# Delta rule: sums of squares taken inside the convolution stage, and the output norm's gating moved ahead of its exponentials

## The chip, the cores and the metric

The kernel runs on one core of a Trainium2 chip. The metric is the device time of one execution in microseconds. Rows come from one profiled execution; the other times are runs without a profile.

## What is computed

The reference is one inference step of two layers of a hybrid decoder for 512 prompt tokens and 8 requests of 8 sample tokens (576 tokens in all), with width 1024. The change lies in the second layer's gated delta rule, which has 8 heads of width 128:

```python
qkv, new_conv = causal_conv(qkv, conv_buf, lp['gdn_conv_w'], None)
qkv = jax.nn.silu(qkv).reshape(bsz, t, 3, GDN_HEADS, GDN_HEAD_DIM)
q = l2norm(qkv[:, :, 0]) * (GDN_HEAD_DIM ** -0.5)
k = l2norm(qkv[:, :, 1])
v = qkv[:, :, 2]
...
o, new_gdn = gated_delta(q, k, v, g, beta, s0, chunk)
o = rmsnorm(o, lp['gdn_norm_w']) * jax.nn.silu(z)
```

`l2norm(x)` is `x * rsqrt(sum(x*x) + 1e-6)` over the 128 channels of a head; `rmsnorm(o, w)` is `o * rsqrt(mean(o*o) + 1e-6) * w` over the same 128 channels.

## The kernel before

A program has five engines with a queue each: TensorE (PE, matmuls), ScalarE (ACT), VectorE (DVE), GpSimd (POOL) and SyncE (SP, which issues DMAs). The kernel is a row of stages. `stage` (L90) opens a block in which each engine has a program of its own, in order; the programs meet only at counted semaphores. Behind each stage all engines meet at a barrier (L94, L97), so a stage lasts until its slowest engine is done.

Activations lie with channels on the 128 partitions and the 576 tokens along the free axis. All weights stream through a ring of three chunks (`fill_ring`, L228, SP's queue); ACT makes the high part of each chunk (`split_high`, L249, the cast on L259) and POOL the low part (`split_low`, L263, the subtraction on L271), and a product is three matmuls (`split_products`, L406, the matmul on L411). `K.mm` counts finished units of work of PE.

The delta rule (`gdn`, L2543) works on its 8 heads in two groups of four (the loop over `p`, L2557). For each group these stages follow one another:

1. `project_conv` (L743): the input projection of 12 tiles of 128 channels (4 heads of queries, 4 of keys, 4 of values), a unit `u` each, with the causal convolution and the Silu. A unit is 48 matmuls of 288 columns (two halves of the tokens by 8 slices of the input by 3 products). PE puts unit `u` into two of the eight PSUM banks, in turn over four pairs; from unit 4 on it waits until ACT has copied out the unit of four before (L773). ACT waits for unit `u` on `K.mm` (L785), copies it in four pieces to a two-deep buffer `XC` (L791 to L794), and then makes the Silu of unit `u - 1` (L778), which waits for that unit's convolution on DVE (L806 to L828). In front of each even unit stands the cast of the next chunk.
2. `gdn_l2norm` (L2721), which calls `norm_over_partitions` (L2666) for the 8 tiles of queries and keys: ACT squares a tile (L2701), PE sums it over the partitions by a product with a matrix of ones (L2694, L2695, in full float32, so that each is issued as two matmuls), ACT takes the logarithm of four tiles at once out of PSUM (L2703, L2704); this is done twice, as four tiles of 512 tokens fill four banks and the fifth holds the 64 sample tokens of each. Then come four exponentials of two tiles each (L2708), which make rsqrt, and DVE multiplies each tile in place (L2724). Beside this PE turns the kept rows of the convolution (L837), DVE copies them to `rows` (L2715) and SP stores them (L845, L846).
3. `gdn_pair` (L2745), twice: the delta rule itself for two heads.
4. `gdn_norm` (L2728): the same norm for the 4 output tiles, through `norm_over_partitions` too. DVE multiplies each tile by its rsqrt (L2735), waits for itself, and multiplies by the norm weight and by `K.YT`, which holds silu(z) (L2738).

`project_conv` is also used in the first layer (L899), where no norm of this kind follows.

Of the kernel before, what the change touches and what calls it, by code (L numbers as in the profile page):

```python
# [88 lines left out]
@contextmanager  # L89
def stage(nc, *names):  # L90

    at = nc.next_id()
    sems = [nc.alloc_semaphore(f"{name}_{at}") for name in names]
    with nc.Block(no_gpsimd_drain=True) as block:  # L94
        yield (block, *sems)
    nc.clear_and_free_semaphores(sems)
    nc.all_engine_barrier()  # L97
# [642 lines left out]
    return last  # L740


def project_conv(nc, K, name, first, n_ch, HW, bias, SX, keep, work):  # L743


    NHIST = NB * (CONVK - 1)
# [4 lines left out]
    CO = work[:, XW:XW + 2 * TOK].rearrange("p (s n) -> p s n", s=2)  # L751
    before = K.end[first - 1] if first else 0
    last_chunk = first + n_ch // 2 - 1
    with stage(nc, f"{name}_raw", f"{name}_kept", f"{name}_tap", f"{name}_conv",
               f"{name}_silu", f"{name}_zero") as (block, raw_ready, kept, tap, conv_done, silu_done, zeroed):
        @block.sync
        def _(sp):
            fill_ring(K, sp, last_chunk + RING)
# [20 lines left out]

        @block.scalar  # L780
        def _(act):
            for u in range(n_ch):
                if u % 2 == 0:
                    split_high(K, act, first + u // 2 + 1)
                act.wait_ge(K.mm, before + u + 1)  # L785
                if u >= 2:
                    act.wait_ge(conv_done, u - 1)
                    act.wait_ge(kept, u - 1)
                s = XC[:, u % 2, PW:].rearrange("p (b s) -> p b s", b=NB)
                b = 2 * (u % 4)  # L790
                act.copy(XC[:, u % 2, CONVK - 1:CONVK - 1 + HALF], K.PS[:, b, 0:HALF]).then_inc(raw_ready, 1)  # L791
                act.copy(XC[:, u % 2, CONVK - 1 + HALF:PW], K.PS[:, b + 1, 0:SEQ - HALF]).then_inc(raw_ready, 1)
                act.copy(s[:, :, CONVK - 1:], K.PS[:, b + 1, SEQ - HALF:HALF].rearrange("p (b s) -> p b s", b=NB)).then_inc(raw_ready, 1)
                act.copy(s[:, :, 0:CONVK - 1], HW[:, u, 0:NHIST].rearrange("p (b s) -> p b s", b=NB)).then_inc(raw_ready, 1)  # L794
                if u >= 1:
                    silu(act, u - 1)
            silu(act, n_ch - 1)

        @block.vector
# [1743 lines left out]
def gdn(nc, K):  # L2543

    with ExitStack() as ctx:
        def sb(name, shape):
            return ctx.enter_context(nc.sbuf_tensor(name, shape, F32))

        C = Ctx()
        C.beta, C.gcum, C.dl, C.beg, C.g = (sb(f"g_{n}", [P, TT, GH]) for n in ("beta", "gc", "dl", "beg", "g"))  # L2550
        C.nw = sb("g_nw", [P, 1])
        HW = sb("g_HW", [P, 2, 12, NB * (CONVK - 1) + CONVK])
        rows = K.X[:, 0:1536]
        gdn_scalars(nc, K, K.at["ba"], C, HW)
        high = K.YT[:, 8:16, :].rearrange("p k n -> p (k n)")
        HH = GH // 2
        for p in range(2):  # L2557
            with ExitStack() as c2:
                SX = c2.enter_context(nc.sbuf_tensor(f"g_SX{p}", [P, 3 * HH, TP], F32))
                cols = gdn_cols(p)  # L2560
                with ExitStack() as c3:
                    keep = c3.enter_context(nc.sbuf_tensor(f"g_keep{p}", [P, 12, 27], F32))
                    project_conv(nc, K, f"gconv{p}", K.at["gconv"] + 6 * p, 12, HW[:, p], False, SX, keep, high)
                    gdn_l2norm(nc, K, SX, high, 2 * HH, HH, (keep, rows, cols))
# [101 lines left out]
def norm_over_partitions(nc, K, tiles, high, scale, apply, conv=None):  # L2666


    N = len(tiles)
    RS = high[:, 0:N * TOK].rearrange("p (s n) -> p s n", s=N)  # L2670
    with stage(nc, "squared", "summed", "logged", "rs_ready", "used", "kept_turned", "kept_out") as (
            block, squared, summed, logged, rs_ready, used, kept_turned, kept_out):
        if conv:
            keep, rows, cols = conv

            @block.sync
            def _(sp):
                sp.wait_ge(kept_out, 3)
                store_conv_state(K, sp, rows, K.o_gdn_conv_p[0], K.o_gdn_conv_s[0], cols)
        else:  # L2680
            @block.sync
            def _(sp):
                sp.wait_ge(K.state_out, 16 * K.n_state_out)

        @block.tensor
        def _(pe):
            if conv:
                turn_kept(K, pe, keep, 12).then_inc(kept_turned, 1)
            for i in range(N):
                pe.wait_ge(squared, i + 1)  # L2690
                if i == 4:
                    pe.wait_ge(logged, 2)
                c = i % 4
                pe.matmul(K.PS[:, c, :], K.ones[:], RS[:, i, 0:SEQ], start=True, stop=True)  # L2694
                pe.matmul(K.PS[:, 4, c * TS:(c + 1) * TS], K.ones[:], RS[:, i, SEQ:TOK], start=True, stop=True).then_inc(summed, 1)  # L2695

        @block.scalar
        def _(act):
            for b in range(0, N, 4):
                for i in range(b, b + 4):  # L2700
                    act.activation(RS[:, i, :], tiles[i], ACT.Square).then_inc(squared, 1)  # L2701
                act.wait_ge(summed, b + 4)
                act.activation(RS[:, b:b + 4, 0:SEQ], K.PS[:, 0:4, :], ACT.Ln, scale=scale, bias=K.eps[:]).then_inc(logged, 1)  # L2703
                act.activation(RS[:, b:b + 4, SEQ:TOK], K.PS[:, 4, 0:4 * TS].rearrange("p (s n) -> p s n", s=4), ACT.Ln,  # L2704
                               scale=scale, bias=K.eps[:]).then_inc(logged, 1)
            for i in range(0, N, 2):
                act.wait_ge(logged, 2 * (i // 4 + 1))
                act.activation(RS[:, i:i + 2, :], RS[:, i:i + 2, :], ACT.Exp, scale=-0.5).then_inc(rs_ready, 1)  # L2708

        @block.vector  # L2710
        def _(dve):
            if conv:
                dve.wait_ge(kept_turned, 1)
                for i in range(3):
                    dve.tensor_copy(rows[0:27, 512 * i:512 * (i + 1)], K.PS[0:27, 5 + i, :]).then_inc(kept_out, 1)  # L2715
            for i in range(N):
                dve.wait_ge(rs_ready, i // 2 + 1)
                apply(dve, i, RS[:, i, :]).then_inc(used, 1)


def gdn_l2norm(nc, K, SX, high, n, n_q, conv):  # L2721

    tiles = [SX[:, i, 0:TOK] for i in range(n)]
    norm_over_partitions(nc, K, tiles, high, 1.0, lambda dve, i, rs: dve.scalar_tensor_tensor(  # L2724
        tiles[i], tiles[i], P ** -0.5 if i < n_q else 1.0, rs, ALU.mult, ALU.mult), conv)


def gdn_norm(nc, K, C, SX, high, n, h0):  # L2728

    tiles = [SX[:, i, 0:TOK] for i in range(n)]  # L2730
    with ExitStack() as ctx:
        link = ctx.enter_context(nc.semaphore(f"norm_link{h0}"))

        def apply(dve, i, rs):
            dve.tensor_tensor(tiles[i], tiles[i], rs, ALU.mult).then_inc(link, 1)  # L2735
            dve.wait_ge(link, i + 1)
            y = K.YT[:, h0 + i, 0:TOK]
            return dve.scalar_tensor_tensor(y, tiles[i], C.nw[:, 0:1], y, ALU.mult, ALU.mult)  # L2738
        norm_over_partitions(nc, K, tiles, high, 1.0 / P, apply)
# [920 lines left out]
```

## Time and profile before

| | |
|---|---|
| median of 3 runs | 3141.55 us (3140.38 to 3143.14) |
| profiled execution, time | 3145.86 us |
| its span, first to last instruction | 3144.1 us |
| PE busy | 2689.2 us (86%) |
| DVE busy | 1297.9 us (41%) |
| ACT busy | 924.6 us (29%) |
| POOL busy | 900.1 us (29%) |
| mean granted TensorE clock | 0.907 of 2.4 GHz |

Busy times are shares of the whole span; what one stage is bound by is read in that stage alone. A row of a timeline gives the start in us, the duration, the engine, the source line, the operation, what it writes and reads with the shape, how many instructions were merged, and in brackets how long the engine was idle before it and what released it. "PEq L97" and the like is the barrier between two stages.

### The profile page before, as it was taken

What the parts mean: (1) busy time and instruction counts of PE and PEld (TensorE: products, weight loads), DVE (VectorE), ACT (ScalarE), POOL (GpSimd) and SP (SyncE); (2) the same over time, 40 slices, a digit from 0 to 9 for tenths busy, and PEclk for the clock granted to TensorE, in tenths of its full rate; (3) what the DMA queues carried; (4) which work ended last, traced back from release to release, by engine and by line L of the source; (5) the groups of instructions that cost most, each with busy time, mean ns of one, the idle gap of its engine ahead of it and who ended that gap; (6) DMA issues with size and microseconds to landing.
All of it is one profiled execution on the core that took longest, in us unless ns stands there. A gap on an engine that the chain in (4) does not pass through costs nothing. (4 is left out here: it accounts for less than half of the span.)

```text
span 3144.1 us, 47114 instructions
## 1 busy us (share of the span) xinstructions
PE 2689.2 (86%) x19631; PEld 2414.0 (77%) x19631; DVE 1297.9 (41%) x2561; ACT 924.6 (29%) x1629; POOL 900.1 (29%) x447
## 2 busy tenths in 40 slices
PE   6766578989797999997878986988998878799998
PEld 5734278855596999996757875777998668799997
DVE  5665231167624322233564456443102642522224
ACT  4211122056334211124342234222223543511212
POOL 2231022123235333334223322332321004533331
PEclk9866789999898999998888988888999999899999
DMA  4100225545021222222210011101222072122221
GB/s 154 57 1 24 57 90 92 136 146 217 9 68 41 94 81 81 82 80 72 70 58 15 17 55 56 29 10 61 84 86 96 1 202 91 56 91 83 81 81 57
DMA packets 217826, 232.93 MB, mean 74 GB/s; under 512 B 41036, under 2 KB 186924, under 8 KB 217006
## 3 DMA queue, kind: packets, MB, share of 16 engines
q1 hardware_dynamic: 207086, 225.47, 23.6%
q10 hardware_dynamic: 10528, 4.44, 0.6%
q8 instruction: 156, 2.56, 0.4%
q14 instruction: 56, 0.46, 0.0%
HBM read 207.93 MB, written 48.35 MB: 82 GB/s over the span
## 5 line engine op out<-in xcount | busy, mean ns | idle before, releaser
L271 POOL TENSOR_TENSOR WRr<-WR,WH 128x2048 fp32r<-128x2048 f32 (+3 forms) x98 | 442.8, 4519 | 843.3 <-ACT WH L259 843.3
L2099 PE MATMUL PS<-HHr,WRr 128*128 128x288 f32 x1152 | 344.2, 299 | 0.0
L411 PE MATMUL PS<-HHr,WH 128*128 128x288 f32 (+1 forms) x928 | 277.7, 299 | 49.5 <-PEq L97 49.5
L411 PE MATMUL PS<-YTr,WRr 128*128 128x288 f32 x1024 | 304.1, 297 | 0.0
L259 ACT CAST WH<-WR 128x2048 fp32r<-128x2048 f32 (+3 forms) x98 | 180.5, 1841 | 363.5 <-DMA WR<-in_mlp_w 191.0
L411 PE MATMUL PS<-YTr,lt_WX 128*128 128x288 f32 x1408 | 281.7, 295 | 0.0
L411 PE MATMUL PS<-HTr,WH 128*128 128x288 f32 (+1 forms) x928 | 277.1, 299 | 0.0
L411 PE MATMUL PS<-HHr,WRr 128*128 128x288 f32 (+1 forms) x928 | 277.1, 299 | 0.0
L411 PE MATMUL PS<-WH,HHr 128*128 128x256 f32 (+3 forms) x760 | 220.0, 290 | 21.3 <-PEq L97 21.3
L2099 PE MATMUL PS<-HHr,WH 128*128 128x288 f32 x768 | 228.9, 298 | 9.3 <-POOL HTr L2087 8.9
L271 POOL TENSOR_TENSOR WRr<-WR,lt_WX 128x2048 fp32r<-128x2048 f32 x35 | 162.1, 4630 | 235.1 <-ACT lt_WX L259 235.1
L2099 PE MATMUL PS<-HTr,WH 128*128 128x288 f32 x768 | 227.4, 296 | 0.0
L411 PEld LDWEIGHTS PS<-YTr,lt_WX 128*128 128x128 f32 x1408 | 227.2, 188 | 0.1
L2099 PEld LDWEIGHTS PS<-HHr,WRr 128*128 128x128 f32 x1152 | 220.1, 191 | 0.0
L411 PE MATMUL PS<-WRr,HHr 128*128 128x256 f32 (+3 forms) x760 | 217.1, 286 | 0.0
L411 PE MATMUL PS<-WH,HTr 128*128 128x256 f32 (+3 forms) x760 | 217.0, 286 | 0.0
L411 PEld LDWEIGHTS PS<-HHr,WH 128*128 128x128 f32 (+1 forms) x928 | 174.3, 188 | 52.5 <-issue 51.0
L411 PEld LDWEIGHTS PS<-YTr,WRr 128*128 128x128 f32 x1024 | 192.8, 188 | 0.0
L411 PEld LDWEIGHTS PS<-HTr,WH 128*128 128x128 f32 (+1 forms) x928 | 174.3, 188 | 1.5
L411 PEld LDWEIGHTS PS<-HHr,WRr 128*128 128x128 f32 (+1 forms) x928 | 174.2, 188 | 1.6
L2483 DVE TENSOR_TENSOR YT<-YT 128x576 f32<-128x576 f32 x64 | 54.7, 855 | 277.4 <-ACT YT L2372 266.3
L2498 DVE TENSOR_TENSOR lt_AHf<-lt_AHf,PS 128x576 f32<-128x576 f32 x96 | 72.5, 755 | 210.0 <-PE PS L411 210.0
(646 smaller groups left out, 6182.4 us busy)
## 6 DMA issues: line engine op xcount, KB each, us to landing
WR<-in_mlp_w SPq DMA_DIRECT2D x64, 1024.0 KB, 5.3
WR<-in_cd_w_in SPq DMA_DIRECT2D x34, 1024.0 KB, 5.4
out_dil_s<-in_cache_dil_kv SPq DMA_DIRECT2D x2, 7936.0 KB
WR<-in_ab_w_in SPq DMA_DIRECT2D x10, 1024.0 KB, 5.3
past_rows<-in_cache_nsa_kv SPq DMA_DIRECT2D x16, 256.0 KB, 3.5
YT<-in_state_ssm ACTq DMA_DIRECT2D x16, 256.0 KB, 4.6
out_ssm_s<-YT SPq DMA_DIRECT2D x16, 256.0 KB
WR<-in_ab_w_in SPq DMA_DIRECT2D x16, 256.0 KB, 4.4
```

Of the source, the lines that this page charges most:

```text
L259: act.copy(high_slot(K, i, used), K.WR[:, n % RING, 0:used]).then_inc(K.hi, 1)
L271: pool.tensor_tensor(K.WRr[:, n % RING, 0:used], K.WR[:, n % RING, 0:used], high_slot(K, i, used).bitcast(F32), ALU.subtract).then_inc(K.l ...
L411: last = pe.matmul(out, a, b, start=(n == 0), stop=(n == 3 * len(terms) - 1))
L2099: last = pe.matmul(out, a[:, k, c], h[:, k, x], start=(n == 0), stop=(n == 3 * KT - 1))
L2483: dve.tensor_tensor(x, x, x, ALU.mult).then_inc(sq_done, 1)
L2498: dve.tensor_tensor(acc, acc, ps, ALU.add).then_inc(acc_done, 1)
```

## The change

`project_conv` gets a buffer `RS`. Where it is given (the delta rule's two calls), PE uses three pairs of banks for the units and keeps banks 6 and 7 for sums. Behind the Silu of a tile of queries or keys, ACT squares the tile into `RS`; PE sums tile `i` behind unit `i + 2`; ACT copies the sum from PSUM over `RS` in its iteration `i + 3`. PE waits before sum `i` until sum `i - 1` is copied, as all sums use the same two banks.

`gdn_l2norm` becomes a stage of its own: logarithms of two tiles each from `RS` in SBUF, then exponentials of two tiles each, and DVE's products as before. `gdn_norm` becomes one too: DVE multiplies silu(z) by the output and the weight first (`gated`) and by the rsqrt last; the exponentials are made of one tile each. `norm_over_partitions` goes. `RS` is a new allocation of 8 tiles of 576 floats on each partition, alive through the convolution and the l2-norm.

```diff
-def project_conv(nc, K, name, first, n_ch, HW, bias, SX, keep, work):
+def project_conv(nc, K, name, first, n_ch, HW, bias, SX, keep, work, RS=None):
...
+    n_sums, pairs = (0, 4) if RS is None else (RS.shape[1], 3)
...
             for u in range(n_ch):
                 if u % 2 == 0:
                     W = split_wait(K, pe, first + u // 2)
-                if u >= 4:
-                    pe.wait_ge(raw_ready, 4 * (u - 3))
-                proj_matmuls(K, pe, W, "T", u % 2, u % 4).then_inc(K.mm, 1)
+                if u >= pairs:
+                    pe.wait_ge(raw_ready, 4 * (u - pairs + 1))
+                proj_matmuls(K, pe, W, "T", u % 2, u % pairs).then_inc(K.mm, 1)
+                if 0 <= u - 2 < n_sums:
+                    i = u - 2
+                    pe.wait_ge(squared, i + 1)
+                    if i:
+                        pe.wait_ge(sum_kept, i)
+                    pe.matmul(K.PS[:, 6, :], K.ones[:], RS[:, i, 0:SEQ], start=True, stop=True)
+                    pe.matmul(K.PS[:, 7, 0:TS], K.ones[:], RS[:, i, SEQ:TOK], start=True, stop=True).then_inc(summed, 1)
...
                 if u >= 1:
                     silu(act, u - 1)
+                if 0 <= u - 1 < n_sums:
+                    act.wait_ge(silu_done, u)
+                    act.activation(RS[:, u - 1, :], SX[:, u - 1, 0:TOK], ACT.Square).then_inc(squared, 1)
+                if 0 <= u - 3 < n_sums:
+                    act.wait_ge(summed, u - 2)
+                    act.copy(RS[:, u - 3, 0:SEQ], K.PS[:, 6, :])
+                    act.copy(RS[:, u - 3, SEQ:TOK], K.PS[:, 7, 0:TS]).then_inc(sum_kept, 1)
...
+def gdn_l2norm(nc, K, SX, RS, n_q, keep, rows, cols):
...
+            for i in range(0, N, 2):
+                act.activation(RS[:, i:i + 2, :], RS[:, i:i + 2, :], ACT.Ln, scale=1.0, bias=K.eps[:]).then_inc(logged, 1)
+            for i in range(0, N, 2):
+                act.wait_ge(logged, i // 2 + 1)
+                act.activation(RS[:, i:i + 2, :], RS[:, i:i + 2, :], ACT.Exp, scale=-0.5).then_inc(rs_ready, 1)
...
+            for i in range(N):
+                x = SX[:, i, 0:TOK]
+                dve.wait_ge(rs_ready, i // 2 + 1)
+                dve.scalar_tensor_tensor(x, x, P ** -0.5 if i < n_q else 1.0, RS[:, i, :], ALU.mult, ALU.mult).then_inc(used, 1)
...
+def gdn_norm(nc, K, C, SX, high, N, h0):
...
+            act.wait_ge(logged, 1)
+            for i in range(N):
+                act.activation(RS[:, i, :], RS[:, i, :], ACT.Exp, scale=-0.5).then_inc(rs_ready, 1)
...
+            for i in range(N):
+                dve.scalar_tensor_tensor(ys[i], tiles[i], C.nw[:, 0:1], ys[i], ALU.mult, ALU.mult).then_inc(gated, 1)
+            for i in range(N):
+                dve.wait_ge(gated, i + 1)
+                dve.wait_ge(rs_ready, i + 1)
+                dve.tensor_tensor(ys[i], ys[i], RS[:, i, :], ALU.mult).then_inc(used, 1)
```

## Rows read from the trace of the kernel before

**Rows 1.** Busy time by stage: from:to, length, then each engine's busy time (instructions).

```profile
core 0: us, PE busy (x) PEld busy (x) DVE busy (x) ACT busy (x) POOL busy (x), PEclk, DMA share, GB/s
...
1530.00:1606.00 76.00, 76.00 (x568) 75.78 (x567) 56.19 (x110) 26.24 (x60) 29.83 (x6) 0.99 0.23 70
1611.00:1640.00 29.00, 14.42 (x44) 8.45 (x44) 7.31 (x11) 16.30 (x19) 0.00 (x0) 0.74 0.03 7
1812.00:1832.00 20.00, 6.68 (x16) 3.51 (x16) 6.03 (x8) 9.52 (x10) 0.00 (x0) 0.67 0.09 27
1840.00:1910.00 70.00, 70.00 (x530) 70.00 (x529) 56.16 (x110) 26.27 (x60) 25.45 (x5) 1.00 0.24 76
```

**Rows 2.** Timeline of PE: the last matmul of the first group's projection.

```profile
1605.73 0.29 PE L411 MATMUL PS<-HHr,WRr 128*128 128x288 f32 x1
```

**Rows 3.** Timeline of ACT, last two units of the convolution stage and what follows.

```profile
1599.70 0.40 ACT L791 COPY YT<-PS 128x288 f32<-128x288 f32 x1 [3.11 <-PE PS L411]
...
1602.00 0.69 ACT L778 ACTIVATE g_SX<-YT 128x576 f32<-128x576 f32 x1 [1.42 <-DVE YT L828]
1606.06 0.40 ACT L791 COPY YT<-PS 128x288 f32<-128x288 f32 x1 [3.37 <-PE PS L411]
...
1606.81 0.71 ACT L778 ACTIVATE g_SX<-YT 128x576 f32<-128x576 f32 x1
1610.38 0.68 ACT L778 ACTIVATE g_SX<-YT 128x576 f32<-128x576 f32 x1 [2.86 <-DVE YT L828]
1611.83 2.40 ACT L2701 ACTIVATE YT<-g_SX 128x576 f32<-128x576 f32 x4 [0.77 <-PEq L97]
```

**Rows 4.** Timeline of PE: ones-matmuls of the first l2-norm stage.

```profile
1617.72 1.08 PE L2694 MATMUL PS<-YT,ones 128*128 128x512 f32 x2
...
1618.81 1.08 PE L2694 MATMUL PS<-YT,ones 128*128 128x512 f32 x2
...
1623.05 1.46 PE L2694 MATMUL PS<-YT,ones 128*128 128x512 f32 x2 [2.99 <-ACT YT L2701]
```

**Rows 5.** Instructions of two lines: ACT's copies from PSUM in the delta rule, ns min/median/max.

```profile
L2875 ACT COPY g_SX<-PS x8: 586/594/603, 1716.9 to 2112.8; 128x512 f32<-128x512 f32 x8
...
L2876 ACT COPY g_SX<-PS x8: 217/230/243, 1717.4 to 2113.2; 128x64 f32<-128x64 f32 x8
```

**Rows 6.** PE behind waits (timeline), and busy time with granted clock behind two.

```profile
1398.09 0.59 PE L411 MATMUL PS<-YTr,WH 128*128 128x288 f32 x2 [3.06 <-DVE lt_AHf L2505]
...
1499.92 0.29 PE L411 MATMUL PS<-HHr,WH 128*16 128x288 f32 x1 [1.54 <-PEq L97]
...
1927.09 1.72 PE L2694 MATMUL PS<-YT,ones 128*128 128x512 f32 x2 [2.99 <-ACT YT L2701]
...
1398.00:1402.00 4.00, 3.91 (x18) 3.91 (x19) 3.52 (x10) 2.17 (x5) 0.00 (x0) 0.57 0.01 2
1499.90:1503.90 4.00, 3.98 (x31) 2.91 (x32) 2.90 (x12) 0.00 (x0) 0.69 (x4) 1.00 0.84 254
```

**Rows 7.** Timeline of ACT and DVE in the two l2-norm stages.

```profile
1631.65 1.28 ACT L2708 ACT_TABLE_LOAD   x1
1632.95 4.32 ACT L2708 ACTIVATE YT<-YT 128x1152 f32<-128x1152 f32 x4
...
1634.14 5.44 DVE L2724 SCALAR_TENSOR_TENSOR g_SX<-g_SX,YT 128x576 f32<-128x576 f32 x8 [17.65 <-ACT YT L2708]
...
1916.12 2.40 ACT L2701 ACTIVATE YT<-g_SX 128x576 f32<-128x576 f32 x4 [0.76 <-SPq L97]
...
1938.19 5.44 DVE L2724 SCALAR_TENSOR_TENSOR g_SX<-g_SX,YT 128x576 f32<-128x576 f32 x8 [17.41 <-ACT YT L2708]
```

**Rows 8.** Timeline of ACT and DVE in the first output norm.

```profile
1824.25 2.22 ACT L2708 ACTIVATE YT<-YT 128x1152 f32<-128x1152 f32 x2
...
1825.45 0.76 DVE L2735 TENSOR_TENSOR g_SX<-g_SX,YT 128x576 f32<-128x576 f32 x1 [13.85 <-ACT YT L2708]
...
1830.81 0.82 DVE L2738 SCALAR_TENSOR_TENSOR YT<-g_SX,g_nw,YT 128x576 f32<-128x576 f32 x1
```

More of the change, by code:

```diff
@@ L753, in project_conv @@
     last_chunk = first + n_ch // 2 - 1
+    n_sums, pairs = (0, 4) if RS is None else (RS.shape[1], 3)
     with stage(nc, f"{name}_raw", f"{name}_kept", f"{name}_tap", f"{name}_conv",
-               f"{name}_silu", f"{name}_zero") as (block, raw_ready, kept, tap, conv_done, silu_done, zeroed):
+               f"{name}_silu", f"{name}_zero", f"{name}_squared", f"{name}_summed", f"{name}_kept_sum") as (
+            block, raw_ready, kept, tap, conv_done, silu_done, zeroed, squared, summed, sum_kept):
         @block.sync
@@ L789, in _ @@
                 s = XC[:, u % 2, PW:].rearrange("p (b s) -> p b s", b=NB)
-                b = 2 * (u % 4)
+                b = 2 * (u % pairs)
                 act.copy(XC[:, u % 2, CONVK - 1:CONVK - 1 + HALF], K.PS[:, b, 0:HALF]).then_inc(raw_ready, 1)
@@ L2562, in gdn @@
                     keep = c3.enter_context(nc.sbuf_tensor(f"g_keep{p}", [P, 12, 27], F32))
-                    project_conv(nc, K, f"gconv{p}", K.at["gconv"] + 6 * p, 12, HW[:, p], False, SX, keep, high)
-                    gdn_l2norm(nc, K, SX, high, 2 * HH, HH, (keep, rows, cols))
+                    RS = c3.enter_context(nc.sbuf_tensor(f"g_RS{p}", [P, 2 * HH, TOK], F32))
+                    project_conv(nc, K, f"gconv{p}", K.at["gconv"] + 6 * p, 12, HW[:, p], False, SX, keep, high, RS)
+                    gdn_l2norm(nc, K, SX, RS, HH, keep, rows, cols)
                 with ExitStack() as c3:
@@ L2663, in _ @@
                 dve.tensor_tensor(bef, betaf, eg[:], ALU.mult)
[L2666 to L2683, printed above, removed]
+def gdn_l2norm(nc, K, SX, RS, n_q, keep, rows, cols):
+    N = RS.shape[1]
+    with stage(nc, "logged", "rs_ready", "used", "kept_turned", "kept_out") as (
+            block, logged, rs_ready, used, kept_turned, kept_out):
+        @block.sync
+        def _(sp):
+            sp.wait_ge(kept_out, 3)
+            store_conv_state(K, sp, rows, K.o_gdn_conv_p[0], K.o_gdn_conv_s[0], cols)
@@ L2685, in _ @@
         @block.tensor
         def _(pe):
[L2687 to L2695, printed above, removed]
+            turn_kept(K, pe, keep, 12).then_inc(kept_turned, 1)
@@ L2697, in _ @@
         @block.scalar
         def _(act):
[L2699 to L2705, printed above, removed]
@@ L2706, in _ @@
             for i in range(0, N, 2):
-                act.wait_ge(logged, 2 * (i // 4 + 1))
+                act.activation(RS[:, i:i + 2, :], RS[:, i:i + 2, :], ACT.Ln, scale=1.0, bias=K.eps[:]).then_inc(logged, 1)
+            for i in range(0, N, 2):
+                act.wait_ge(logged, i // 2 + 1)
                 act.activation(RS[:, i:i + 2, :], RS[:, i:i + 2, :], ACT.Exp, scale=-0.5).then_inc(rs_ready, 1)
@@ L2711, in _ @@
         def _(dve):
[L2712 to L2715, printed above, removed]
+            dve.wait_ge(kept_turned, 1)
+            for i in range(3):
+                dve.tensor_copy(rows[0:27, 512 * i:512 * (i + 1)], K.PS[0:27, 5 + i, :]).then_inc(kept_out, 1)
             for i in range(N):
+                x = SX[:, i, 0:TOK]
                 dve.wait_ge(rs_ready, i // 2 + 1)
-                apply(dve, i, RS[:, i, :]).then_inc(used, 1)
@@ L2721, in gdn_l2norm @@
[L2721 to L2739, printed above, removed]
+                dve.scalar_tensor_tensor(x, x, P ** -0.5 if i < n_q else 1.0, RS[:, i, :], ALU.mult, ALU.mult).then_inc(used, 1)
@@ new lines, in gdn_norm, with _ @@
+def gdn_norm(nc, K, C, SX, high, N, h0):
+    tiles = [SX[:, i, 0:TOK] for i in range(N)]
+    ys = [K.YT[:, h0 + i, 0:TOK] for i in range(N)]
+    RS = high[:, 0:N * TOK].rearrange("p (s n) -> p s n", s=N)
+    with stage(nc, "squared", "summed", "logged", "rs_ready", "gated", "used") as (
+            block, squared, summed, logged, rs_ready, gated, used):
+        @block.sync
+        def _(sp):
+            sp.wait_ge(K.state_out, 16 * K.n_state_out)
+        @block.tensor
+        def _(pe):
+            for i in range(N):
+                pe.wait_ge(squared, i + 1)
+                pe.matmul(K.PS[:, i, :], K.ones[:], RS[:, i, 0:SEQ], start=True, stop=True)
+                pe.matmul(K.PS[:, 4, i * TS:(i + 1) * TS], K.ones[:], RS[:, i, SEQ:TOK], start=True, stop=True).then_inc(summed, 1)
+        @block.scalar
+        def _(act):
+            for i in range(N):
+                act.activation(RS[:, i, :], tiles[i], ACT.Square).then_inc(squared, 1)
+            act.wait_ge(summed, N)
+            act.activation(RS[:, :, 0:SEQ], K.PS[:, 0:N, :], ACT.Ln, scale=1.0 / P, bias=K.eps[:])
+            act.activation(RS[:, :, SEQ:TOK], K.PS[:, 4, 0:N * TS].rearrange("p (s n) -> p s n", s=N), ACT.Ln,
+                           scale=1.0 / P, bias=K.eps[:]).then_inc(logged, 1)
+            act.wait_ge(logged, 1)
+            for i in range(N):
+                act.activation(RS[:, i, :], RS[:, i, :], ACT.Exp, scale=-0.5).then_inc(rs_ready, 1)
+        @block.vector
+        def _(dve):
+            for i in range(N):
+                dve.scalar_tensor_tensor(ys[i], tiles[i], C.nw[:, 0:1], ys[i], ALU.mult, ALU.mult).then_inc(gated, 1)
+            for i in range(N):
+                dve.wait_ge(gated, i + 1)
+                dve.wait_ge(rs_ready, i + 1)
+                dve.tensor_tensor(ys[i], ys[i], RS[:, i, :], ALU.mult).then_inc(used, 1)
```

## The prediction

> **What bounds the kernel now.** I read first the busy time by stage, then the timelines of ScalarE (ACT), VectorE (DVE) and TensorE (PE) inside the stages that the diff touches. In the convolution stage PE is busy all of 76.00 us, and all of 70.00 us in the second head group [rows 1]: what PE does there, and any wait put into its program, adds to the time one for one. ACT and DVE are busy 26.24 and 56.19 of the 76 us, so they have room. The norm stages are the opposite: of 29.00 us PE is busy 14.42, ACT 16.30 and DVE 7.31, and of 20.00 us they are busy 6.68, 9.52 and 6.03 [rows 1]. There the time is a chain from engine to engine, and cutting a link shortens the stage.
>
> In the convolution stage the pattern per unit (one 128-channel tile) is plain. PE ends the last unit at 1605.73 + 0.29 = 1606.02 [rows 2]; ACT takes it out of PSUM from 1606.06 and did the same for the unit before from 1599.70: a unit lasts 6.36 us [rows 3]. The Silu that follows the four copies is that of the unit before, at 1606.81 for 0.71 us.
>
> **The change, part by part.**
>
> *Sums inside the convolution.* Each of the two stages gets 8 sums of two matmuls. In the l2-norm stage they follow one another every 1618.81 - 1617.72 = 1.09 us at the full clock [rows 4]. PE has no free time in the stage, so 16 x 1.09 = 17.4 us come on the path.
>
> *The new wait.* Sum i is issued behind unit u = i + 2 and, from i = 1 on, waits until ACT has copied sum i - 1 out of PSUM. ACT does that copy at the end of its iteration u, and this iteration begins with a wait for unit u itself. So the copy can't start before PE has ended unit u, and PE, whose program is in order, then stands with units u + 1 and later queued behind the wait. This holds for u = 3 to 9: 7 stalls a stage, 14 in all. The length of one is ACT's iteration, counted from PE's end T: the Silu starts at T + 0.79 and ends at T + 1.50 [rows 2, 3]; the Square has to wait for it. Four Squares of this shape took 2.40 us, which is four of about 0.67 that overlap by about 0.1 [rows 3], so the Square ends near T + 2.2. The copies of 128x512 and 128x64 from PSUM took 594 and 230 ns [rows 5]; with the same overlap they end near T + 2.8, and PE goes on at about T + 2.85. Without the overlaps it is 3.05, and if Square and Silu overlapped too it is 2.7. I take 2.85: 14 x 2.85 = 39.9 us.
>
> The unit's own bank wait (three pairs of banks in place of four) costs nothing: it asks for copies that ended a whole unit ago, and its cover is 6.36 us. The weight casts on ACT and the subtractions on POOL now come after ACT's longer iteration; as PE's unit grows by more than ACT's work, they still land in time.
>
> *The clock.* No row shows this stall, so I bound it by waits of PE elsewhere. After 3.06 us without work PE came back and fell to 1.2 GHz: the granted clock was 0.57 over the next 4 us, which costs 4 x 0.43 = 1.7 us; the l2-norm's waits of 2.99 us show the same, with two 128x512 matmuls taking 1.46 and 1.72 us in place of 1.08 [rows 4, 6]. After 1.54 us the clock stayed at 1.00 [rows 6]. So none fell at 1.54 and all three at 2.99 and above; going evenly between them, 2.85 us falls in 0.9 of the cases: 12.6 x 1.7 = 21.4 us. The ends are 0 and 14 x 1.7 = 23.8.
>
> The Trainium skill speaks against this change here: TensorE: Matmul & The Clock Gate, section "HAM oscillation — how this bites in real kernels", says that a kernel whose matmul groups are parted by waits pays the throttled restart in every iteration anew. By that the clock's part is 23.8 and the time 3186.7; the three waits above agree with it, and the row at 1.54 us shows that a short wait is spared.
>
> *The l2-norm stages.* Gone are 8 Squares, 8 sums and the two rounds of logarithms between them. What stays in front of DVE's first product is: a table load of 1.28, four logarithms over 128x1152, a table load, and the first exponential. No logarithm of that shape is in the trace; four exponentials of it took 4.32 us [rows 7], and four Squares of half the width 2.40, so 4.8 for the whole width is the upper end; I take 4.32, the row of the same shape. From the second table load to the exponential are 1632.95 - 1631.65 = 1.30 us, from there to DVE 1634.14 - 1632.95 = 1.19 [rows 7]. Sum: 1.29 + 4.32 + 1.30 + 1.19 = 8.1 us behind ACT's start. The first stage starts at 1611.83 [rows 3], so DVE starts at 1619.9 and not at 1634.14: 14.2 us saved. In the second it is 1916.12 + 8.1 = 1924.2 against 1938.19 [rows 7]: 14.0. Together 28.2. The turned conv rows, which DVE copies first, are done well before either start. DVE's eight products and all behind them are unchanged.
>
> The first table load, hidden behind the sums before, is now on the path. The Trainium skill's ScalarE: Activation LUTs, section "What ACT_TABLE_LOAD costs", puts a switch at about 2.66 us with its drain. The row shows 1.30 from load to the next activation, so no drain; by the page's figure the two switches that become exposed would give back 2.7 us more, 3187.
>
> *The output norms.* The gating by weight and z moves ahead of the exponentials: 4 products of about 0.8 us beside PE's sums, and their cover is that DVE is idle 13.85 us there [rows 8]. The exponentials come one tile at a time, so the first is ready about 0.68 us after 1824.25 and DVE starts at 1824.97; four products at 0.68 (eight took 5.44, rows 7) end near 1827.7 in place of 1830.81 + 0.82 = 1831.63 [rows 7, 8]. That saves 3.9 us, 7.8 for both. If that cover were gone, 3.2 us each would come back.
>
> **Sum.** 17.4 + 39.9 + 21.4 - 28.2 - 7.8 = +42.7 us. The profiled execution took 3145.86 us, 4.3 above the median of the runs; against its own time the sum gives 3188.6, against the median 3141.55 it gives 3184.
>
> **The rivals.**
>
> *The clock holds over the stalls.* For it: the stall is a little shorter than the waits that fell, and PE is dense on both sides. Against it: three of three fell at 2.99 to 3.06. The time is 3184 - 21.4 = 3163.
>
> *The copies run ahead and PE doesn't wait (faster).* ACT is idle 3.11 and 3.37 us before each unit's copies [rows 3], and the copy of a sum needs only some 0.7 of it. If ACT had copied sum i - 1 before PE ended unit i + 2, the stalls and the falls of the clock would go, and only the 17.4 us of sums stay: -36.0 + 17.4 = -18.6, 3123. It decides at one point: does ACT reach the copy before or after its wait for unit u? By the code, after; so the idle time doesn't help.
>
> *Longer stalls.* In every second unit the Silu stood 1.42 us more, since DVE ended the convolution late [rows 3]. If that stays, the stalls at u = 4, 6 and 8 grow: 6 x 1.42 = 8.5, 3193. Against it: at the stage's end the Silu shows DVE done 1610.38 - 1606.02 = 4.4 us after PE, and a unit with a stall lasts over 10 us.
>
> *Square and Silu don't share a table.* Then each iteration with a stall reloads twice, 2 x 1.30 more, 14 x 2.6 = 36: 3221. Against it: the Squares at 1611.83 followed a Silu with no load between [rows 3].
>
> **How the numbers follow.** Forecast 0.64, clock holds 0.15, longer stalls 0.12, copies ahead 0.06, tables 0.03. The range takes in the forecast with a stall from 2.7 to 3.05 (-2.1, +2.8) and the second and third cases: 3160 to 3198. A difference under 0.2% (6.3 us) is about what a measurement of this kernel can't tell from no change. Only the case of the copies ahead is faster; a same would need the gains to meet the costs by chance: faster 0.06, same 0.01, slower 0.93.
>
> **What would show it.** In the profile after: PE idle before the ones-matmuls of the convolution stage for some 2.85 us, 7 times a stage, released by ACT's copy; units at those places near 12 us apart; granted clock below 1 in a stage where it was 0.99; l2-norm stages some 14 us shorter; DVE's last product of an output norm 3.9 us earlier. It is wrong if PE shows no such waits, or if ACT reloads tables inside the convolution.

## The result and the profile after

The changed kernel takes 3185.4 us (median of six runs, 3175.8 to 3189.3), the kernel before 3142.35 us (3138.8 to 3147.3) on the same chip: 1.0129 times as long by the means of the runs, with a 95% interval of 1.0109 to 1.0148. The change costs about 1.3%. The six runs lie in two groups: 3175.8 and 3176.6 us with a mean granted clock of 0.908, and 3184.7 to 3189.3 us with 0.903 to 0.905. The profiled execution took 3175.79 us, the fastest of the six, with a span of 3174.0 us against 3144.1 before: 29.9 us more. What follows is read from it; no execution of the upper group, in which the median lies, has a profile.

First the busy time by stage. The columns are from:to, length, the busy time of each engine with its instructions, then the granted clock, the DMA share and GB/s. Of the kernel after, in this order: first convolution stage, first l2-norm, the two pair stages behind it, the convolution stage of the second head group, its two pair stages, and three stretches inside the first convolution stage:

```profile
core 0: us, PE busy (x) PEld busy (x) DVE busy (x) ACT busy (x) POOL busy (x), PEclk, DMA share, GB/s
1520.60:1646.20 125.60, 99.96 (x608) 92.61 (x608) 47.49 (x120) 40.03 (x91) 28.25 (x9) 0.88 0.17 51
1646.20:1661.00 14.80, 2.73 (x12) 1.85 (x12) 7.34 (x12) 11.58 (x10) 0.04 (x1) 0.62 0.04 11
1661.00:1747.40 86.40, 75.61 (x525) 64.85 (x525) 46.21 (x54) 19.88 (x46) 33.84 (x22) 0.88 0.09 23
1747.40:1831.60 84.20, 75.68 (x524) 64.78 (x524) 40.82 (x52) 19.88 (x46) 24.91 (x16) 0.89 0.10 26
1847.10:1977.40 130.30, 104.60 (x608) 95.85 (x609) 47.52 (x120) 40.06 (x92) 28.27 (x9) 0.84 0.16 49
1992.10:2078.20 86.10, 75.58 (x525) 64.85 (x525) 46.21 (x54) 19.87 (x46) 33.87 (x22) 0.88 0.08 22
2078.20:2162.60 84.40, 75.83 (x524) 64.98 (x524) 40.81 (x52) 19.88 (x47) 24.91 (x16) 0.88 0.10 27
...
1564.00:1574.00 10.00, 7.67 (x52) 6.99 (x52) 2.77 (x9) 2.15 (x8) 0.00 (x0) 1.00 0.03 2
1553.70:1557.70 4.00, 4.00 (x20) 3.71 (x19) 0.45 (x2) 0.73 (x1) 3.19 (x1) 0.61 0.18 61
1598.80:1602.80 4.00, 4.00 (x13) 2.96 (x13) 0.96 (x3) 1.24 (x1) 2.69 (x1) 0.50 0.34 118
```

The two convolution stages as a whole were, before:

```profile
1527.73:1611.85 84.12, 78.29 (x576) 78.08 (x577) 59.56 (x120) 30.30 (x68) 30.86 (x9) 0.97 0.24 76
1832.45:1916.15 83.70, 77.87 (x577) 77.67 (x578) 59.53 (x120) 30.34 (x68) 30.79 (x9) 0.97 0.25 76
```

PE now does nothing for about 25 us of each convolution stage, where it was about 6: these 6 stand behind the last unit in both kernels, the other 20 are new and lie inside the stage. The clock over the stage is 0.88 and 0.84 where it was 0.97. The l2-norm stage is short: DVE's products begin 8.5 us into it. The stretch from 1564.00 lies within a unit's length and a wait at the full clock: 7.67 us of work in 10. The last two lines stand behind two of the waits: in one the clock was 0.61 on the mean, in the other it stood at 0.50, half speed (1.2 GHz), for all 4 us.

The wait itself, in PE's timeline of the changed kernel: the last matmul of unit 4 (counted from 0), sum 2 behind it, the next unit. Then the ones-matmuls of both convolution stages as one group, with what ended PE's idle time before them (us, times):

```profile
1561.75 0.29 PE L411 MATMUL PS<-HHr,WRr 128*128 128x288 f32 x1
1564.98 1.10 PE L782 MATMUL PS<-g_RS,ones 128*128 128x512 f32 x2 [2.94 <-ACT g_RS L812]
...
1566.05 0.38 PE L411 MATMUL PS<-HHr,WH 128*128 128x288 f32 x1
```

```profile
L782 PE MATMUL PS<-g_RS,ones x32: 590/992/1192, 1542.2 to 1956.6; 128*128 128x512 f32 x32
its engine sat idle before it (us, times) until:
  ACT g_RS L812: 39.7, 14
```

Fourteen times, 39.7 us in all, PE waited for the second half of ACT's copy of the sum before (L812). What ACT did in those 3 us, from its timeline:

```profile
1562.08 0.40 ACT L800 COPY YT<-PS 128x288 f32<-128x288 f32 x1 [7.65 <-PE PS L411]
...
1562.83 0.70 ACT L787 ACTIVATE g_SX<-YT 128x576 f32<-128x576 f32 x1
1563.56 0.69 ACT L808 ACTIVATE g_RS<-g_SX 128x576 f32<-128x576 f32 x1
1564.15 0.57 ACT L811 COPY g_RS<-PS 128x512 f32<-128x512 f32 x1
1564.62 0.22 ACT L812 COPY g_RS<-PS 128x64 f32<-128x64 f32 x1
...
1572.68 0.40 ACT L800 COPY YT<-PS 128x288 f32<-128x288 f32 x1 [7.85 <-PE PS L411]
...
1595.48 0.40 ACT L800 COPY YT<-PS 128x288 f32<-128x288 f32 x1 [9.42 <-PE PS L411]
...
1609.00 0.40 ACT L800 COPY YT<-PS 128x288 f32<-128x288 f32 x1 [8.97 <-PE PS L411]
```

ACT stood idle 7.65 us, waiting for unit 4, and only then took out unit 4, did the Silu and the Square of unit 3 and finally the copy for which PE waited. The copy's input, sum 1, had been in PSUM since before unit 4 began. The starts of the first copy also give the length of a unit: 1572.68 - 1562.08 = 10.60 us where the clock holds, 1609.00 - 1595.48 = 13.52 where it doesn't. Before, it was 6.36 [rows 3].

The norms, ACT's and DVE's timelines (first l2-norm, first output norm):

```profile
1646.22 1.28 ACT L2701 ACT_TABLE_LOAD   x1 [0.78 <-PEq L97]
1647.52 4.69 ACT L2701 ACTIVATE g_RS<-g_RS,eps 128x1152 f32<-128x1152 f32 x4
1652.23 1.28 ACT L2704 ACT_TABLE_LOAD   x1
1653.52 4.32 ACT L2704 ACTIVATE g_RS<-g_RS 128x1152 f32<-128x1152 f32 x4
1654.72 5.44 DVE L2714 SCALAR_TENSOR_TENSOR g_SX<-g_SX,g_RS 128x576 f32<-128x576 f32 x8 [3.81 <-ACT g_RS L2704]
...
1831.66 3.00 DVE L2751 SCALAR_TENSOR_TENSOR YT<-g_SX,g_nw,YT 128x576 f32<-128x576 f32 x4 [1.39 <-PEq L97]
1842.71 2.40 ACT L2746 ACTIVATE YT<-YT 128x576 f32<-128x576 f32 x4
1843.50 2.76 DVE L2755 TENSOR_TENSOR YT<-YT 128x576 f32<-128x576 f32 x4 [8.84 <-ACT YT L2746]
```

From ACT's start to DVE's first product it is now 8.50 us, against 22.31 [rows 3, 7]. The four gatings take 3.00 us at the start of the output norm, with 8.84 us of idle time behind them, and four products are left at its end.

**Where the time went**, by stage, each counted from PE's first matmul to that of the next stage (us; the two head groups together, four pair stages, the l2-norm counted with the pair stage behind it):

| stretch | before | after | difference |
|---|---|---|---|
| two convolution stages | 84.12 + 83.70 | 125.68 + 130.33 | +88.2 |
| two l2-norms with the first pair stage | 116.50 + 118.24 | 101.10 + 100.75 | -32.9 |
| two second pair stages with the output norm | 104.10 + 108.04 | 99.72 + 99.95 | -12.5 |
| everything behind (1001.67, 995.88) | | | -5.8 |
| everything ahead | | | -7.1 |

The sum is +29.9, the difference of the two spans; the three rows with changed stages alone give +42.8. The last two rows hold no changed instruction: over all the profiles shown here the part behind took 994 to 1002 us and the part ahead 1521 to 1538, and the part ahead differs by as much as 5 us between two executions of one kernel (1527.4 and 1532.1 in experiments 4 and 12).

### The profile page after: what moved, and what is told of

It reads as the page before. It is cut to its first block and busy times, and to the rows that moved or that the text cites. A ratio compares the mean times of both kernels' runs of the same rounds, so it can differ in the third digit from the quotient of the medians.

```text
span 3174.0 us, 47170 instructions
## 1 busy us (share of the span) xinstructions
PE 2693.8 (85%) x19631; PEld 2419.4 (76%) x19631; DVE 1270.6 (40%) x2561; ACT 934.9 (29%) x1665; POOL 895.4 (28%) x447
## 5 line engine op out<-in xcount | busy, mean ns | idle before, releaser
L411 PE MATMUL PS<-HHr,WH 128*128 128x288 f32 (+1 forms) x928 | 288.3, 311 | 41.9 <-PEq L97 41.9
L411 PE MATMUL PS<-HTr,WH 128*128 128x288 f32 (+1 forms) x928 | 284.9, 307 | 0.0
L411 PE MATMUL PS<-HHr,WRr 128*128 128x288 f32 (+1 forms) x928 | 284.3, 306 | 0.0
L411 PEld LDWEIGHTS PS<-HHr,WH 128*128 128x128 f32 (+1 forms) x928 | 183.2, 197 | 44.7 <-issue 43.4
L411 PEld LDWEIGHTS PS<-HTr,WH 128*128 128x128 f32 (+1 forms) x928 | 183.0, 197 | 1.3
L411 PEld LDWEIGHTS PS<-HHr,WRr 128*128 128x128 f32 (+1 forms) x928 | 182.0, 196 | 1.4
L411 PEld LDWEIGHTS PS<-WH,HHr 128*128 128x128 f32 (+1 forms) x760 | 138.7, 182 | 23.5 <-issue 23.2
```

The lines of the kernel that those rows point to most:

```text
L411: last = pe.matmul(out, a, b, start=(n == 0), stop=(n == 3 * len(terms) - 1))
```

## The experiments

The theory: PE's wait is as long as what ACT does between its own wait for unit u and the copy of sum u - 3; some of the waits also cost clock. The rivals: the sums themselves, the bank pairs (three in place of four), or the changed norms carry the time. The first four runs move one block, the copy of a sum, step by step ahead in ACT's iteration, and change nothing else. The block:

```
                if 0 <= u - 3 < n_sums:
                    act.wait_ge(summed, u - 2)
                    act.copy(RS[:, u - 3, 0:SEQ], K.PS[:, 6, :])
                    act.copy(RS[:, u - 3, SEQ:TOK], K.PS[:, 7, 0:TS]).then_inc(sum_kept, 1)
```

**1. The copy ahead of the Square.**

```
+                <the block>
                 if 0 <= u - 1 < n_sums:
                     act.wait_ge(silu_done, u)
...
-                <the block>
```

> The kernel after, with ACT's copy of the sum moved ahead of the Square in the same iteration. Theory (PE stands behind ACT's iteration): the stalls before the sums shrink from 2.94 us to the 2.23 us that the last one of each stage already shows, 12 x 0.71 = 8.5 us, and the clock falls in fewer of them (by the forecast's even path between 1.54 and 2.99 us, 0.48 of the cases and not 0.9, 10 us less): 3185 - 8.5 - 10 = 3167; 3177 if the clock falls as often. Rival (the cost is the work of the sums and the three bank pairs, wherever ACT's copy stands): 3180 to 3190.

Measured: 3155.2 us (3152.0 to 3158.0), 1.0033 of the kernel before (1.0021 to 1.0046). The ones-matmuls of both convolution stages, and the line that says what ended PE's idle time before them (us, times):

```profile
L782 PE MATMUL PS<-g_RS,ones x32: 590/667/1193, 1549.6 to 1936.7; 128*128 128x512 f32 x32
...
  ACT g_RS L809: 31.1, 14
```

A wait is 31.1 / 14 = 2.22 us, and a unit with one 9.90; only two units a stage last 1.5 to 1.6 us longer. So 39.7 - 31.1 = 8.6 us less of waiting saved 30 us of time: most of the falls of the clock went with it. The time is 12 us below the 3167 expected; 4 of the 14 waits were followed by a fall, where the forecast's even path gave about half.

**2. The copy ahead of the Silu.**

```
+                <the block>
                 if u >= 1:
                     silu(act, u - 1)
...
-                <the block>
```

> The copy of the sum moved ahead of the Silu too, still behind the four copies of the unit. Theory: stalls of about 1.6 us, 14 x 1.6 = 22.4; with the sums' 17.4 and the 35.6 us that the norm stages gave back in the trace after: 3142.4 - 35.6 + 17.4 + 22.4 = 3147, the clock almost never falling. Rival: 3180 to 3190.

Measured: 3142.85 us (ten runs, 3139.6 to 3150.3), ratio 1.0004 (0.9993 to 1.0015).

```profile
L782 PE MATMUL PS<-g_RS,ones x32: 590/592/669, 1548.6 to 1929.4; 128*128 128x512 f32 x32
...
  ACT g_RS L807: 23.1, 14
```

1.65 us a wait, units of 9.33, none longer: none of these waits was followed by a fall of the clock.

**3. The copy first in the iteration, behind ACT's wait for unit u.**

```
                     act.wait_ge(K.mm, before + u + 1)
...
+                <the block>
                 s = XC[...]
...
-                <the block>
```

> The copy of the sum first in the iteration, right behind the wait for the unit. Theory: stalls of about 0.85 us, 12 us in all, no fall of the clock: 3136. Rival: 3180 to 3190.

Measured: 3133.8 us (3131.4 to 3137.4), ratio 0.9972 (0.9960 to 0.9985).

```profile
L782 PE MATMUL PS<-g_RS,ones x32: 590/592/667, 1549.4 to 1911.4; 128*128 128x512 f32 x32
...
  ACT g_RS L801: 12.3, 14
```

0.88 us is left, a unit is 8.55. It is the copy itself, which still can't start before PE has ended unit u.

**4. The copy ahead of ACT's wait for unit u.**

```
+                <the block>
                 act.wait_ge(K.mm, before + u + 1)
...
-                <the block>
```

> The copy of the sum ahead of ACT's wait for the unit. Theory: PE never waits for it, no stalls, no fall of the clock, only the sums' 17.4 us stay: 3142.4 - 35.6 + 17.4 = 3124. Rival (work and bank pairs): 3180 to 3190. A third view (the clock falls because float32 sums interrupt the projection, not because PE waits): 3124 + about 21 = 3145.

Measured: 3113.2 us (3110.5 to 3118.4), ratio 0.9905 (0.9888 to 0.9921). The ones-matmuls as a group, with no idle time listed, and PE's timeline at a place like the one above:

```profile
L782 PE MATMUL PS<-g_RS,ones x32: 590/591/592, 1549.1 to 1896.2; 128*128 128x512 f32 x32
```

```profile
1556.36 0.29 PE L411 MATMUL PS<-HHr,WRr 128*128 128x288 f32 x1
1556.49 1.02 PE L782 MATMUL PS<-g_RS,ones 128*128 128x512 f32 x2
...
1557.49 0.38 PE L411 MATMUL PS<-HHr,WH 128*128 128x288 f32 x1
```

All 128x512 matmuls take the same 0.59 us, so the clock was full at every sum, and the sum follows the unit with nothing between. A unit is 7.43 us, 1.07 more than 6.36: that is a sum's price. The convolution stages take 93.47 and 92.54 us. The same sums, three bank pairs and norms as in the changed kernel, without the wait, are faster than the kernel before: the wait, with the clock that it costs, turned the change into a loss. Of the 11 us by which the time is below the expected 3124, some 8 lie in the pair stages: with their norms they took 403.2 us against 446.9 in the kernel before, 43.7 less, where the expectation counted 35.6.

**5. Only the output norm of the change, in the kernel before.**

```
-def gdn_norm(nc, K, C, SX, high, n, h0):
-    ...
+def gdn_norm(nc, K, C, SX, high, N, h0):
+    ...
+                dve.scalar_tensor_tensor(ys[i], tiles[i], C.nw[:, 0:1], ys[i], ALU.mult, ALU.mult).then_inc(gated, 1)
+    ...
```

> The kernel before with the new output norm alone. Theory: the two output norms end 3.8 and 4.4 us earlier, as in the trace after, and nothing else moves: 3143.3 - 8.2 = 3135. Rival (the time that the after and its variants show beyond the sum, some 10 us in the delta rule's pair stages and behind them, comes from this part): 3125.

Measured: 3134.4 us (twelve runs), ratio 0.9973 (0.9964 to 0.9981): 8.5 us by the ratio, 6.0 to 11.3 by its interval. From ACT's start to DVE's end the two output norms went from 18.47 to 14.65 and from 19.10 to 15.12 us in the trace of this run, together 7.8, and to 14.63 and 14.71 in that of the change, together 8.2. This part of the change is worth what its chain shows.

**6. Only the three bank pairs, in the kernel before.**

```
...
-                if u >= 4:
-                    pe.wait_ge(raw_ready, 4 * (u - 3))
-                proj_matmuls(K, pe, W, "T", u % 2, u % 4).then_inc(K.mm, 1)
+                if u >= pairs:
+                    pe.wait_ge(raw_ready, 4 * (u - pairs + 1))
+                proj_matmuls(K, pe, W, "T", u % 2, u % pairs).then_inc(K.mm, 1)
...
-                b = 2 * (u % 4)
+                b = 2 * (u % pairs)
...
```

> The kernel before with three pairs of banks in place of four in the delta rule's two convolution stages. Theory: the wait asks for copies that ended a unit ago, no change, 3143 within 0.2%. Rival (the third pair is part of the cost): slower by more than 6 us.

Measured: 3144.1 us against 3143.9, ratio 0.9999 (0.9989 to 1.0010). The bank pairs cost nothing that these twelve runs can tell (the interval is -3.5 to +3.1 us), and the stages last as long as before (84.11 and 83.69 us); this rival is out.

**7. Experiment 4 with each sum taken twice.**

```
-                    pe.matmul(K.PS[:, 6, :], K.ones[:], RS[:, i, 0:SEQ], start=True, stop=True)
-                    pe.matmul(K.PS[:, 7, 0:TS], K.ones[:], RS[:, i, SEQ:TOK], start=True, stop=True).then_inc(summed, 1)
+                    for again in range(2):
+                        pe.matmul(K.PS[:, 6, :], K.ones[:], RS[:, i, 0:SEQ], start=True, stop=True)
+                        last = pe.matmul(K.PS[:, 7, 0:TS], K.ones[:], RS[:, i, SEQ:TOK], start=True, stop=True)
+                    last.then_inc(summed, 1)
```

> The copy-ahead version with each of the 16 sums made twice (the second writes the same values over the first). Theory (a sum costs PE's own time once PE doesn't wait, 1.07 us): 3113 + 17 = 3130. Rival (sums hide beside the projection, and the version's gain over the sum of the terms comes from there): 3113 to 3118.

Measured: 3142.9 us (ten runs), ratio 0.9998 (0.9988 to 1.0007), some 13 more than expected. In the convolution stages the price is as expected: units of 8.52 us, 101.3 and 101.45 us a stage, 16.7 together more than in experiment 4. The rest lies where no instruction was changed: the four pair stages (here and below each with the norm stage counted with it in the table above) took 104.98, 104.01, 104.87 and 101.13 us in place of 102.15, 100.01, 101.01 and 100.00, 11.8 more. So the total of this run doesn't price a sum; the unit does.

**8 and 11. Experiment 4 with the last four sums of each stage behind the last unit**, into the banks that are free there, and their logarithms taken from PSUM.

```
...
+            if n_sq:
+                pe.wait_ge(squared, n_sq)
+                pe.wait_ge(raw_ready, 4 * n_ch)
+                for j in range(4):
+                    i = n_sums + j
+                    pe.matmul(K.PS[:, j, :], K.ones[:], RS[:, i, 0:SEQ], start=True, stop=True)
+                    pe.matmul(K.PS[:, 4, j * TS:(j + 1) * TS], K.ones[:], RS[:, i, SEQ:TOK], start=True, stop=True)
...
+            act.activation(RS[:, h:N, 0:SEQ], K.PS[:, 0:4, :], ACT.Ln, scale=1.0, bias=K.eps[:]).then_inc(logged, 1)
...
```

> The copy-ahead version with the last four sums of each stage made behind the last unit, into the banks of the units before, where PE has nothing to do while DVE and ACT finish the last tile; their logarithms then read PSUM. Theory: 8 sums leave PE's busy stretch, 8 x 1.07 = 8.6 us: 3105. Rival (the stage's end is no shorter cover than 5 us, or the wait for the last copies pushes the sums past it): 3109 to 3113.

> The version with the last four sums behind the last unit, with more runs, beside the copy-ahead version. Theory: 3.5 to 4.3 us saved in each convolution stage, 7 us less than the copy-ahead version, if the pair stages fall alike. Rival: no difference (within 3 us).

Measured: 3112.6 us (ratio 0.9900, 0.9878 to 0.9922), and again 3114.8 (0.9907, 0.9892 to 0.9922). The convolution stages are shorter, 89.98 and 88.83 us in place of 93.47 and 92.54, and in the second run 89.81 and 89.05. The time as a whole can't be told from that of experiment 4, so the 7 to 9 us expected don't show in it. In the second run the pair stages took 104.9, 104.0, 101.4 and 100.2 us, 7.3 more than in experiment 4, as much as was gained; in the first they took 102.6, 100.2, 101.2 and 100.1, 0.9 more. The two runs are of one kernel, so this difference isn't the edit's.

**9. The changed kernel once more** (no edit).

> The kernel after once more, for a second profile. Theory: a stalled unit lasts 10.61 us where the clock holds and 12 to 13.5 where it falls; the two profiles differ in how many stalls let it fall, and the convolution stages differ by that, 1.5 to 2.9 us for each, while the idle times of PE before the sums stay at 2.94 us. Rival (the length of the wait varies): idle times that differ from 2.94.

Measured: 3177.8 us, one execution.

```profile
L782 PE MATMUL PS<-g_RS,ones x32: 590/832/1193, 1544.2 to 1958.7; 128*128 128x512 f32 x32
...
  ACT g_RS L812: 39.7, 14
```

The wait is the same to 0.1 us in 40. The clock isn't: the first convolution stage took 122.93 us in place of 125.68, with units of 10.6 and of 12.1 to 12.2 and none of 13.5, while the second took 130.39 (130.33) with both kinds of longer units. The falls cost 24.1 us in all, 27.0 in the first profile.

**10. Experiment 4 with two extra DVE copies of 128x576 at the end of the l2-norm**, which shift all that follows.

```
+            dve.wait_ge(used, N)
+            for j in range(2):
+                dve.tensor_copy(RS[:, 2 * j + 1, :], RS[:, 2 * j, :])
```

> The copy-ahead version with two copies of 128x576 more on DVE at the end of each l2-norm stage, so that the delta rule's pair stages start about 1.3 us later and nothing else changes. Theory (a pair stage takes about 100 or about 104 us by how the clock's rise and fall lie against it): the time moves by something else than the 2.6 us added, pair stages change by up to 4 us each, from -2 to +18 in all. Rival (a pair stage depends on what PE did in the stage before, which is as in the copy-ahead version): +2.6 us, 3116, every pair stage within 0.5 us of that version's.

Measured: 3114.4 us (3111.2 to 3123.6), ratio 0.9916 (0.9898 to 0.9933). The pair stages took 102.47, 99.83, 102.85 and 101.31, together 3.3 more than in experiment 4, the copies included, which make each l2-norm stage 0.86 us longer. The rest lies in the second head group, so not every stage is within 0.5 us of experiment 4's, as the rival had it. But one kernel's executions differ by more than that (experiments 8 and 11), so the run settles nothing.

**12. Experiment 4 once more** (no edit).

> The copy-ahead version once more, with more runs, to stand beside the version with the last four sums behind the last unit: 3113, within 4 us.

Measured: 3120.3 us (3111.0 to 3121.7), ratio 0.9915 (0.9900 to 0.9930), with pair stages of 102.15, 100.03, 101.01 and 100.02. The median is 7 us above the 3113 expected, outside its 4 us. That this version beats both kernels holds in both runs.

**The runs side by side.** With the nine executions of experiments 4 and 12 as the base (median 3115.3), a wait costs its idle time and about 0.24 us more (10.61 - 7.43 = 3.18 for 2.94, 9.90 - 7.43 = 2.47 for 2.22, 9.33 - 7.43 = 1.90 for 1.65, 8.55 - 7.43 = 1.12 for 0.88). The two timelines of PE show where the 0.24 us go: without a wait the sum starts at 1556.49, 0.16 us ahead of the recorded end of the matmul before it (1556.36 + 0.29), and its two 128x512 matmuls take 1.02 us, where behind a wait they take 1.10. What units last beyond that is the clock's:

| copy of the sum | wait | units longer than that | base + waits + clock | measured |
|---|---|---|---|---|
| ahead of ACT's wait | none | none | 3115.3 | 3113.2, 3120.3 |
| behind it | 0.88 | none | 3115.3 + 15.7 = 3131.0 | 3133.8 |
| ahead of the Silu | 1.65 | none | 3115.3 + 26.6 = 3141.9 | 3142.85 |
| ahead of the Square | 2.22 | 4 of 14 | 3115.3 + 34.6 + 6.3 = 3156.2 | 3155.2 |
| the change | 2.94 (2.23 twice) | 12 of 14 | 3115.3 + 43.1 + 27.0 = 3185.4 | 3185.4 |

One number, the position of the copy in ACT's program, orders all five. That the last row meets the median to 0.1 us is chance: its 27.0 us of clock are those of an execution that took 3175.8 us, and with the 24.1 us of experiment 9 the row is 3182.5.

## Why the prediction was right, and where it was not

**The mechanism was right.** PE waits 14 times, for the copy of the sum before, since that copy stands behind ACT's wait for the very unit that PE has just ended; the forecast of 3184 us lies 1.4 below the median. Moving the copy alone takes 65 to 72 us off (3185.4 to 3120.3 and 3113.2), more than the change's whole cost. How close the forecast came is partly luck: 1.4 us is little beside the 13.5 us from the shortest to the longest of the six runs, and two misses cancel, as told below.

**Sums.** 16 x 1.07 = 17.1 us by the units; the prediction's 17.4 from [rows 4] holds.

**The new wait.** 12 x 2.94 + 2 x 2.23 = 39.7 us of idle time against 39.9. The iteration has the parts that were read from [rows 2, 3, 5], with the overlaps taken; the last wait of a stage is shorter, as no Square is left there, and this the prediction didn't see. Nor did it see the 0.24 us that a wait costs beside its idle time: in the stages' length the waits are 43.1 us, 3.2 more.

**The clock** is the term that was mis-sized. The prediction had 12.6 falls at 1.7 us, 21.4 us, and held 23.8 for the upper end. Of the 14 waits 12 were followed by a fall, which fits; but six of them cost 1.5 to 1.6 us and the other six 2.9 to 3.0 (units of 12.1 to 12.2 and of 13.5 to 13.6 against 10.61, and of 11.5 against 9.90 at a stage's last wait), 27.0 us together (24.1 in experiment 9), both above the upper end. The rows behind a wait in [rows 6] showed 4 us at 0.57 and no more; behind the wait that ended at 1598.38 the clock was still at 0.50 over 1598.80 to 1602.80, in the fence above. The bound taken from one row was the low clock's length in that row, not the longest. The Trainium skill's TensorE: Matmul & The Clock Gate, section "HAM oscillation — how this bites in real kernels", describes a kernel in which every group of matmuls behind a wait pays the restart anew. Of the 14 waits of the change 12 agree, 4 of the 14 of experiment 1 (2.22 us), and none of experiments 2 and 3 (1.65 and 0.88 us).

**The l2-norm.** 13.81 and 13.58 us saved, 27.4 against 28.2. Four logarithms took 4.69 us, not 4.32, near the upper end of 4.8. From the load to the first activation it is 1.30 and 1.29 us at the two switches, and the second load starts 0.02 us behind the last logarithm. The Trainium skill's ScalarE: Activation LUTs, section "What ACT_TABLE_LOAD costs", gives 2.66 us with a drain, which isn't met here.

**The output norm.** 8.2 us against 7.8 in the trace, and alone in experiment 5 some 8.5 by the runs and 7.8 in its trace. The moved gating gives 3.8 us in each norm; the rest is that ACT waited 3.80 us for PE's sums in the second norm, and 4.38 before.

**The pair stages** are what the prediction left out. Together with the norms they became 45.4 us shorter, and the norms account for 27.4 + 8.2 = 35.6. The other 9.8 us are in stages whose instructions are unchanged; of the kernel before they are

```profile
1640.40:1728.30 87.90, 76.37 (x524) 65.31 (x524) 46.44 (x54) 19.88 (x46) 33.87 (x22) 0.87 0.08 22
1728.35:1813.10 84.75, 75.92 (x524) 65.06 (x524) 40.83 (x52) 19.88 (x46) 24.90 (x16) 0.88 0.10 27
1944.50:2034.40 89.90, 78.98 (x525) 67.94 (x525) 46.10 (x54) 19.87 (x46) 33.88 (x22) 0.84 0.08 21
2034.40:2122.50 88.10, 79.00 (x524) 67.88 (x524) 40.83 (x52) 19.87 (x46) 24.96 (x16) 0.85 0.09 26
```

and after they have the same counts of matmuls at a clock of 0.88 to 0.89. So the total is right partly by two misses that cancel: the convolution stages cost 88.2 - 78.7 = 9.5 us more than forecast, and the pair stages gave 9.8 back. In the second profile (experiment 9) both are 6.8. That the two are alike is chance as far as the runs show, and what they are in an execution near the median, of which there is no profile, isn't known.

**The rivals.** That the clock holds is refuted by the units of 12 and 13.5 us, that the copies run ahead by the 14 waits; experiment 4 is this rival built, and at 3113 to 3120 us it is still faster than the 3123 that the prediction gave it. Longer stalls from a late Silu don't show: twelve waits are all 2.94, and with units of over 10 us DVE is done in time. Nor do tables reload: Silu and Square follow one another at 1562.83 and 1563.56 with no load between. That the bank pairs cost nothing agrees with experiment 6, within its 3 us.

## What to carry to other kernels

Where an engine must empty a buffer before another may refill it, look at what stands ahead of the emptying in its program: if it is a wait for the second engine's current piece of work, the two run in turns, however idle the emptying engine is. Four lines moved ahead of one wait turned 1.3% lost into 0.9% gained. And a repeated wait of 2 to 3 us is dearer than it looks: shortening it from 2.94 to 2.22 us saved 30 us, of which the waits were some 9 and the clock 21.

## What the runs showed that was not expected

A pair stage, whose instructions are the same in every kernel here, takes 84.7 to 86.6 us by itself in most of the profiles and 87.8 to 89.1 in others (with the shorter norms counted with it, about 100 or 104). The difference goes with when the granted clock comes and goes in it. The second group's first pair stage, in 4 us slices that begin 0.87 us behind DVE's l2-norm products: the second, sixth and seventh of the kernel before,

```profile
1948.50:1952.50 4.00, 4.00 (x10) 2.03 (x9) 1.88 (x3) 1.33 (x2) 0.00 (x0) 0.64 0.30 71
...
1964.50:1968.50 4.00, 3.30 (x18) 3.07 (x18) 1.25 (x2) 1.38 (x2) 0.00 (x0) 0.57 0.00 0
1968.50:1972.50 4.00, 4.00 (x23) 4.00 (x23) 0.00 (x0) 1.38 (x2) 2.50 (x2) 0.58 0.00 0
```

and the second, fifth and sixth of the kernel after:

```profile
1996.18:2000.18 4.00, 4.00 (x17) 2.26 (x16) 2.79 (x4) 1.33 (x2) 0.00 (x0) 0.88 0.32 78
...
2008.18:2012.18 4.00, 1.10 (x5) 0.93 (x5) 4.00 (x5) 0.53 (x3) 0.69 (x1) 0.83 0.00 0
2012.18:2016.18 4.00, 3.87 (x28) 3.64 (x27) 0.30 (x1) 2.08 (x3) 0.82 (x1) 0.75 0.00 0
```

In the second slice PE does 17 matmuls at 0.88 where it did 10 at 0.64; and behind the pause of PE that follows (it is busy 1.10 of the 4 us from 2008.18), the clock is low for parts of two slices (0.83, 0.75) where it was low for nearly two whole ones (0.57, 0.58). The kernel alone doesn't set the pattern. The profiles of experiments 4 and 12, one kernel, agree within 0.02 us (102.15 and 102.15, 100.01 and 100.03), but those of experiments 8 and 11, also one kernel, don't; nor do the two of the changed kernel (101.10 and 103.86 for the first stretch). The first group's second pair stage of experiments 8 and 11:

```profile
1720.78:1806.12 85.34, 75.94 (x524) 65.08 (x524) 41.52 (x53) 20.58 (x48) 24.95 (x16) 0.88 0.10 28
1723.41:1812.12 88.71, 78.88 (x525) 67.80 (x525) 41.55 (x53) 20.58 (x48) 24.95 (x16) 0.85 0.10 27
```

The work is the same, the clock 0.88 and 0.85. The times of the runs part in the same way: of the ten of experiment 2, six took 3139.6 to 3143.0 us at a mean clock of 0.912 to 0.914 and four 3148.0 to 3150.3 at 0.908 to 0.910; its profile is of the latter, with pair stages 7.5 us longer than in experiment 4. So one profile can show some 7 us more or less in stages that no edit touched, and a stage is better priced by its own length than by the total. Where the medians move too, as in experiment 7 (27.6 us over the base, 16.7 of them in the convolution stages), the edit may shift how often the long form comes; that isn't shown. Experiment 10 was to move the pattern on purpose and moved too little to say. What sets the moment at which the clock rises there stays open.
